# Twelve of sixteen latent heads: value products in three single-pass products, value projections behind the scores, query drain ahead of the rotation's sum

## What was changed

The value product of pairs 0 to 5 (twelve heads) becomes `split_weigh`: for the first three key blocks, values and probabilities are each split into a rounded part and a remainder, and three single-pass products take the place of the float32 product; the fourth block (128 columns) stays float32. To feed it, ACT writes the transposed probabilities rounded (`MPTH`, and the fourth block unrounded into `MPTF`, so four copies where there were three) and rounds the pair's values (`values_hi`, 128 x 768); DVE subtracts for the remainders: `values_lo` (128 x 768, both inputs in SBUF) once per pair, and `turned_lo` (512, 384 and 256 columns, one input in PSUM) once per head. The new buffers lie in tiles 12 to 15 of the outputs. PE waits for the remainders before each of these value products.

The order changes in pairs 1 to 6: PE makes the pair's values right after the scores instead of after the transposition of a; DVE drains them between the row maxima and `normalise`. In pairs 0 to 6 DVE drains `qn` of a before the rotation's sum instead of after it. The values get a chunk of their own (512 columns), ahead of `qr`; the keys' chunk shrinks to 512 columns, so that there are five chunks per pair, still in four slots, and ACT rounds one more chunk before a's copies. At the end of the kernel the DVE instruction over four tiles becomes two over two.

```diff
+SPLIT_PAIRS = 6
     for p in range(MLA_H // 2):
         a, b = 2 * p + 2, 2 * p + 3
+        if p:
+            tokens([f"mv{p}.{half}" for half in range(2)], f"mv{p}", 0, 2 * LORA_K)
         if p < MLA_H // 2 - 1:
             whole(f"qr.{p + 1}", QLORA_K)
             whole(f"qn.{a}", QLORA_K)
-        values = [(f"mv{p}.{half}", f"mv{p}", 0, 2 * LORA_K, 0) for half in range(2)] if p else []
-        ...
+            add((f"kn.{a}", f"kn.{a}", 0, LORA_K), (f"kn.{b}", f"kn.{b}", 0, LORA_K))
             whole(f"qn.{b}", QLORA_K)
 ...
+            def split_weigh(n):
+                out, own = ps[:, 4 + 3 * (n % 2), :], slice(n % 2 * P, n % 2 * P + P)
+                pe.wait_ge(a_pt, (n + FOX_H) * 3 + 3)
+                pe.wait_ge(mv_lo, n // 2 + 1)
+                pe.wait_ge(turned_lo_done, n + 1)
+                for j in range(NT - 1):
+                    bank, col, length = COLS[j]
+                    at = slice(bank * T + col, bank * T + col + length)
+                    pe.matmul(out[:, j * P:T], MVH[:, j, own], MPTH[:, at], start=j == 0, stop=False)
+                    pe.matmul(out[:, j * P:T], MVL[:, j, own], MPTH[:, at], start=False, stop=False)
+                    pe.matmul(out[:, j * P:T], MVH[:, j, own], MPTL[:, at], start=False, stop=False)
+                pe.matmul(out[:, (NT - 1) * P:T], MV[:, NT - 1, own], MPTF[:, :], start=False, stop=True).then_inc(a_o, 1)
 ...
             def mla_pair(p):                                   # PE
                 mla_scores(a)
                 mla_scores(b)
+                if p:
+                    mla_values(p)
                 group(f"qr.{p + 1}", *CQ_)
                 group(f"qn.{a + 2}", *CQ_)
                 mla_turn(a)
-                if p:
-                    mla_values(p)
                 group(f"kn.{a + 2}", *L_)
                 group(f"kn.{b + 2}", *L_)
-                mla_weigh(a)
+                weigh_head(a)
 ...
+            def values_hi(p):                                  # ACT
+                product(f"mv{p}.1")
+                act.activation(MVH[:, 0:NT - 1, :], MV[:, 0:NT - 1, :], ACT.Copy).then_inc(mv_hi, 1)
             def mla_pair(p):
                 mla_exp(a)
                 mla_exp(b)
+                if 0 < p < SPLIT_PAIRS:
+                    values_hi(p)
+                if p:
+                    casts(chunk_of(f"mv{p}.0") + RING)
                 casts(chunk_of(f"qr.{p + 1}") + RING)
                 mla_turned(a)
 ...
+            def turned_lo(n):                                  # DVE
+                for b, length in enumerate((T, 3 * P, 2 * P)):
+                    dve.wait_ge(a_pt, (n + FOX_H) * 3 + b + 1)
+                    ...
             def mla_softmax(p):
                 for h in range(2):
                     row_maxima(2 * p + h + FOX_H, h, 2 + 3 * h)
+                if p:
+                    drain_values(p, 0)
+                    drain_values(p, 1)
                 for h in range(2):
                     normalise(2 * p + h + FOX_H, h, MP[:, h, :])
             def mla_pair(p):
                 mla_softmax(p)
+                if p < SPLIT_PAIRS:
+                    values_lo(p)
                 drain_rope(p + 1)
                 rope(swapped(TURNED, range(4)))
+                drain_q(a + 2)
                 rotated(p + 1)
-                drain_q(a + 2)
-                if p:
-                    drain_values(p, 0)
-                    drain_values(p, 1)
+                if p < SPLIT_PAIRS:
+                    turned_lo(a)
                 drain_k(a + 2)
 ...
                 head_out(a)
+                if p < SPLIT_PAIRS:
+                    turned_lo(b)
                 drain_q(b + 2)
 ...
-            for first, end in ((0, 4), (4, 6), (6, 8)):
+            for first, end in ((0, 2), (2, 4), (4, 6), (6, 8)):
```

More of the change, by code:

```diff
@@ L409, in on_chip_model @@
         TURNED = nc.alloc_sbuf_tensor_at("TURNED", [P, T], F32, offset=sumsq_at)
+        mpt_at = mol_at + MLA_H * T * 4
+        MPTH = over("MPTH", [P, 5 * 2 * P], mpt_at, F32R)
+        MPTL = over("MPTL", [P, 5 * 2 * P], mol_at + 2 * SPLIT_PAIRS * T * 4, F32R)
+        MPTF = over("MPTF", [P, P], mol_at + (2 * SPLIT_PAIRS + 3) * T * 4)
+        MVH = over("MVH", [P, NT, 2 * P], hh_at + 2 * SPLIT_PAIRS * T * 4, F32R)
+        MVL = over("MVL", [P, NT, 2 * P], hh_at + (2 * SPLIT_PAIRS + 2) * T * 4, F32R)
         CKV = nc.alloc_sbuf_tensor_at("CKV", [P, LORA_K, T], F32, offset=mol_at)
@@ L484, in on_chip_model @@
         late_gain = sem("late_gain")
+        mv_hi, mv_lo, turned_lo_done = sem("mv_hi"), sem("mv_lo"), sem("turned_lo_done")
         half_done, half_x, half_sq, half_sum, half_std, half_inv, half_rstd = (
@@ L1197, in mla_pair @@
                 a, b = 2 * p, 2 * p + 1
+                weigh_head = split_weigh if p < SPLIT_PAIRS else mla_weigh
                 mla_scores(a)
                 mla_scores(b)
+                if p:
+                    mla_values(p)
                 group(f"qr.{p + 1}", *CQ_)
@@ L1202, in mla_pair @@
                 mla_turn(a)
[L1203 to L1204 removed]
                 group(f"kn.{a + 2}", *L_)
                 group(f"kn.{b + 2}", *L_)
[L1207 removed]
+                weigh_head(a)
                 mla_turn(b)
                 group(f"qn.{b + 2}", *CQ_)
[L1210 removed]
+                weigh_head(b)
             def last_pair(p):
@@ L1677, in mla_turned @@
             def mla_turned(n):
-                copy_turned(n + FOX_H, 2 + 3 * (n % 2), MPT[:, :])
+                if n >= 2 * SPLIT_PAIRS:
+                    copy_turned(n + FOX_H, 2 + 3 * (n % 2), MPT[:, :])
+                    return
+                B, at = 2 + 3 * (n % 2), (n + FOX_H) * 3
+                act.wait_ge(a_t, at + 1)
+                act.activation(MPTH[:, 0:T], ps[:, B, :], ACT.Copy).then_inc(a_pt, 1)
+                act.wait_ge(a_t, at + 2)
+                act.activation(MPTF[:, :], ps[:, B + 1, 3 * P:T], ACT.Copy)
+                act.activation(MPTH[:, T:T + 3 * P], ps[:, B + 1, 0:3 * P], ACT.Copy).then_inc(a_pt, 1)
+                act.wait_ge(a_t, at + 3)
+                act.activation(MPTH[:, 2 * T:2 * T + 2 * P], ps[:, B + 2, 0:2 * P], ACT.Copy).then_inc(a_pt, 1)
+            def values_hi(p):
+                product(f"mv{p}.1")
+                act.activation(MVH[:, 0:NT - 1, :], MV[:, 0:NT - 1, :], ACT.Copy).then_inc(mv_hi, 1)
             def mla_out(n):
@@ L1720, in _ @@
             query_hi(1)
+            values_hi(0)
             casts(chunk_of("mv0.0") + 3)
@@ L2368, in head_out, with values_lo @@
                                   ).then_inc(m_y, 1)
+            def values_lo(p):
+                dve.wait_ge(mv_hi, p + 1)
+                dve.tensor_tensor(MVL[:, 0:NT - 1, :], MV[:, 0:NT - 1, :], MVH[:, 0:NT - 1, :].bitcast(F32), ALU.subtract
+                                  ).then_inc(mv_lo, 1)
+            def turned_lo(n):
+                for b, length in enumerate((T, 3 * P, 2 * P)):
+                    dve.wait_ge(a_pt, (n + FOX_H) * 3 + b + 1)
+                    at = slice(b * T, b * T + length)
+                    last = dve.tensor_tensor(MPTL[:, at], ps[:, 2 + 3 * (n % 2) + b, 0:length], MPTH[:, at].bitcast(F32),
+                                             ALU.subtract)
+                last.then_inc(turned_lo_done, 1)
             def mla_softmax(p):
```

## The computation

```python
def mla_mixer(h, w_dq, q_norm_g, w_uq, w_out, k_nope, k_rope, v, cos, sin):
    q = (rmsnorm_2(h @ w_dq, q_norm_g) @ w_uq).reshape(b, s_len, MLA_HEADS, MLA_NOPE + MLA_ROPE)
    q_rope = apply_rope(q[..., MLA_NOPE:], cos[:, None, :], sin[:, None, :])
    ...
    sc = (jnp.einsum('bqhd,bkhd->bhqk', qn, k_nope) + jnp.einsum('bqhr,bkr->bhqk', qr, k_rope)) * scale
    sc = jnp.where(kpos[None, :] < (qpos[:, None] // CHUNK + 1) * CHUNK, sc, -jnp.inf)
    p = jax.nn.softmax(sc, axis=-1)
    return jnp.einsum('bhqk,bkhd->bqhd', p, v)          # then  @ w_out
```

## Baseline

| | us |
|---|---|
| median of 3 runs | 2179.95 (2179.41 to 2180.51) |
| the profiled execution, its own time | 2181.31 |
| the profiled execution, span in the profile | 2179.5 |
| PE busy | 2164.7 (99%) |
| DVE busy | 1214.3 (56%) |
| POOL busy | 965.6 (44%) |
| ACT busy | 896.8 (41%) |
| granted TensorE clock | 0.999 of full |

### Profiler output for the unedited kernel

The page is one execution under the profiler, slowest core; times in us unless marked ns, Lnnn a source line. Parts: engine busy times, 40 slices in busy tenths (PEclk is TensorE's granted clock), DMA queues, the critical chain, the costliest instruction groups (busy, mean ns, idle before and its releaser), DMA issues.

```text
span 2179.5 us, 26216 instructions
## 1 busy us (share of the span) xinstructions
PE 2164.7 (99%) x10428; PEld 1773.7 (81%) x10428; DVE 1214.3 (56%) x1714; ACT 896.8 (41%) x1405; POOL 965.6 (44%) x741
## 2 busy tenths in 40 slices
PE   9999999999999999999999999999999999999998
PEld 6887788878888888777888888888888888888887
DVE  4975423478996126775566661177676425666511
ACT  5225422353343234675533332255454434333322
POOL 4434345555565435322554444443222254444442
PEclk9999999999999999999999999999999999999999
DMA  5222223333332323211233323322211233333332
GB/s 184 78 68 68 73 82 97 99 95 97 97 97 92 97 77 104 68 50 61 93 97 97 97 95 97 99 95 68 63 53 48 65 99 97 97 97 97 96 97 87
DMA packets 59097, 191.76 MB, mean 88 GB/s; under 512 B 6592, under 2 KB 8800, under 8 KB 58976
## 3 DMA queue, kind: packets, MB, share of 16 engines
q1 hardware_dynamic: 58976, 190.09, 28.1%
HBM read 187.96 MB, written 2.10 MB: 87 GB/s over the span
## 4 chain that ended last, share of the span: by engine, by line
PE 94%; DVE 3%; DMA 1%; ACT 1%; issue 1%; POOL 0%; SPq 0%; DVEq 0%; ACTq 0%
PE ps L607 27%; PE ps L608 26%; PE ps L609 26%; PE ps L1179 2%; PE ps L1066 1%; PE ps L692 1%; PE ps L693 1%; PE ps L694 1%; PE ps L1057 1%; DMA RAW<-weights 1%; PE ps L1128 1%; DVE TURNED L1758 1%; PE ps L1097 1%; PE ps L784 1%; DVE RT L2356 0%
## 5 line engine op out<-in xcount | busy, mean ns | idle before, releaser
L599 POOL TENSOR_TENSOR WLO<-RAW,WHI 128x512 fp32r<-128x512 f32 (+1 forms) x733 | 963.3, 1338 | 1181.1 <-ACT WHI L1281 1178.2
L1281 ACT ACTIVATE WHI<-RAW 128x1024 fp32r<-128x1024 f32 (+3 forms) x379 | 374.2, 989 | 683.8 <-DMA RAW<-weights 487.0
L607 PE MATMUL ps<-HH,WHI 128*128 128x512 f32 x1194 | 470.8, 394 | 0.8 <-POOL WLO L599 0.8
L609 PE MATMUL ps<-HH,WLO 128*128 128x512 f32 x1194 | 465.0, 389 | 0.0
L608 PE MATMUL ps<-HL,WHI 128*128 128x512 f32 x1194 | 464.9, 389 | 0.0
L1761 DVE SCALAR_TENSOR_TENSOR CV<-U,PAR,CV 128x512 f32<-128x512 f32 x264 | 301.6, 1159 | 27.9 <-ACT CV L1530 22.9
L607 PEld LDWEIGHTS ps<-HH,WHI 128*128 128x128 f32 x1194 | 224.2, 188 | 52.7 <-issue 3.8
L608 PEld LDWEIGHTS ps<-HL,WHI 128*128 128x128 f32 x1194 | 224.3, 188 | 47.6 <-issue 2.2
L609 PEld LDWEIGHTS ps<-HH,WLO 128*128 128x128 f32 x1194 | 224.2, 188 | 46.8
L607 PE MATMUL ps<-ACTH,WHI 128*128 128x512 f32 (+1 forms) x550 | 209.5, 381 | 0.0
L609 PE MATMUL ps<-ACTH,WLO 128*128 128x512 f32 (+1 forms) x550 | 209.3, 381 | 0.0
(11 more groups left out here) (350 smaller groups left out, 3254.9 us busy)
## 6 DMA issues: line engine op xcount, KB each, us to landing
RAW<-weights SPq DMA_DIRECT2D x288, 512.0 KB, 3.5
RAW<-weights SPq DMA_DIRECT2D x56, 384.0 KB, 3.1
RAW<-weights SPq DMA_DIRECT2D x29, 256.0 KB, 2.6
RAW<-weights SPq DMA_DIRECT2D x8, 320.0 KB, 2.8
outT<-X SPq DMA_DIRECT2D x8, 256.0 KB, 2.2
X<-xT SPq DMA_DIRECT2D x3, 512.0 KB, 8.7
X<-xT SPq DMA_DIRECT2D x2, 256.0 KB, 3.3
RESET<-resets SPq DMA_DIRECT2D x1, 512.0 KB, 9.0
```

The source lines that it names most:

```text
L599: pool.tensor_tensor(WLO[:, slot, w], RAW[:, slot, w], WHI[:, slot, w].bitcast(F32), ALU.subtract).then_inc(w_lo, 1)
L607: pe.matmul(out, wh, hh, start=first, stop=False)
L609: return pe.matmul(out, wl, hh, start=False, stop=last)
L1281: act.activation(WHI[:, slot, 0:cols], RAW[:, slot, 0:cols], ACT.Copy).then_inc(w_hi, 1)
```

## Expected

PE, 94% of the chain, was taken as the bound. Pairs 1 to 5 +3.0, pair 0 +0.3, pair 6 nothing and the last stage -0.15 gave +3.1 on the 2179.95 median: 2183 us, range 2175.5 to 2188.

## Measured

The edit hardly moved the run time (+0.13%).

The changed kernel takes 2183.55 us (median of 20 runs, 2181.91 to 2185.61); the kernel before took 2180.32 beside it (20 runs, 2179.41 to 2182.34). The ratio is 1.0013, 95% interval 1.0007 to 1.0019: slower by some 2.8 us (the medians are 3.2 apart), which is more than nothing and less than 0.2%. The profiled span went from 2179.5 to 2181.8 us, at a granted clock of 0.999 in both.

The account below looks back on a forecast made before the run.

Parts of the forecast that it names:

- the cover case: Rival: POOL's pieces meet DVE's PSUM reads, so no new PE wait appears; -6.5 us, about 2173.5; chance 0.17.
- The products: PE's split value products in pairs 0 to 5: 0.37 us saved per head, 4.4 us for twelve heads.
- Values behind the scores: PE's values moved behind the scores find their banks drained, saving 0.33 us per pair in pairs 1 to 6.
- The walk: DVE's chain through one pair, without POOL: `QNF` done at 12.45 us after b's scores, `turned_lo` at 14.55.
- POOL's price: POOL pieces beside DVE's SBUF-only reads delay DVE by 1.7 us per pair, between nothing and 2.4.
- The new waits: PE in pairs 1 to 5: second keys wait 0.76 us for `QNF`, a's value product 0.7 for `turned_lo`, restarts included.
- b's product: PE's wait at head b's value product: 0.2 us per pair, bounds nothing to 0.5, as about every second pair is hit.
- a cushion of 2.9: At head b, DVE was taken to stand idle 2.9 us ahead of each output's remainder.
- The pairs: Net per pair: +0.6 us in each of pairs 1 to 5 (+3.0), +0.3 in pair 0, nothing in pair 6.
- a sign of being wrong: Pairs over 32.5 us were named as one sign that the forecast is wrong.
- The tail: Last stage, two DVE instructions over two tiles for one over four: -0.15 us, bounds -0.5 to +0.1.
- The third rival: `QNF` drained ahead of the sum brings nothing: the two waits add up the same, result as forecast; no chance given.

Follow-up runs that it names:

- e4: Changed kernel with no head split (float32 value products throughout), keeping the new order and last stage: 2179.85 us, ratio 0.9998 to the kernel before.
- e2: Changed kernel with ACT rounding the next values' chunk after a's copies instead of ahead of them: 2183.23 us, ratio 1.0014 to the kernel before.
- e7: Changed kernel with e9's two ACT moves and e6's two DVE moves together: 2174.62 us, ratio 0.9973 to the kernel before.
- e6: Changed kernel with a's `turned_lo` ahead of the rotation's sum and b's ahead of the remainder of a's output: 2184.93 us, ratio 1.0021 to the kernel before.
- e5: Kernel before with only the last stage changed, two DVE instructions over two tiles for one over four: 2179.19 us, ratio 0.9994 to the kernel before.
- e1: Changed kernel with `normalise` of head a moved ahead of the value drains on DVE: 2182.77 us, ratio 1.0012 to the kernel before.
- e8: Changed kernel without DVE's `values_lo` and `turned_lo`, same number of PE products, for timing alone: 2176.78 us, ratio 0.9985 to the kernel before.
- e9: Changed kernel, ACT only: next values' chunk rounded after a's copies (except pair 0), next `qn` chunk after b's: 2177.26 us, ratio 0.9988 to the kernel before.
- e3: Changed kernel with the rotation's sum put ahead of the `QNF` drain again: 2185.05 us, ratio 1.0022 to the kernel before.

## Afterwards

### Why the prediction was right

It gave 2183, +3.1; measured are 2183.55, +2.8 by the ratio and +3.2 by the medians. The mechanism held: the products save what was priced, and DVE, held up by POOL, gives it back as two waits of PE. That the number is so close is in part luck, since the spans of the two traces differ by 2.3 only. (The range's lower end, 2175.5, is called half of the cover case, which would be 2176.7; nothing hangs on it.) Step by step:

- **The products.** 0.37 per head forecast; b's product went from 2.15 to 1.79, 0.36. The row's price of the float32 product held, so the saving is 0.36 and not 0.52, my estimate from the four passes of "FP8 and Floating Point Precision" of the Trainium skill, section TensorE Precision Notes, at the single-pass price.
- **Values behind the scores.** 0.33 forecast, 0.39 measured in pair 4, 0.07 of which is the restart after the transposition, which now falls on the keys (2.82 without a wait for 2.75). e4 adds what the prediction had only for the split kernel: a `QNF` wait comes with the reordering alone.
- **The walk.** `QNF` was to be done 14.15 after b's scores and was at 14.08 (1632.43 - 1618.35); `turned_lo` at 16.25, was at 16.07. `values_lo` took 0.95 (0.96 by the slope) and held DVE for 0.86 (0.9).
- **POOL's price.** 1.7 forecast, 1.81 measured, and of the forecast's kind: `RT` +0.37, `TURNED` +1.44, while `QRS`, `QNF` and `turned_lo`, which read PSUM, kept their 0.69 and 1.48. e2 shows the third piece by itself: without it `TURNED` took 3.21, 1.00 less.
- **The new waits.** 0.76 and 0.7 forecast, 1.46. In pair 4 the second keys started 2.05 after the first, without a wait 1.46 or so (e2, e7), and the product 2.09 after them for 1.36: 0.59 + 0.73, with the restart of 0.09 inside the product 1.41.
- **b's product.** 0.2 on average forecast; pair 1 lost 0.40 and pair 5 0.49, the others nothing, 0.18. The number held, its reason only in part. I counted on a cushion of 2.9 ahead of the outputs' remainders, but that mean takes in b's outputs and one wait of 10.6; ahead of a's output, pair 4 of the kernel before has 1.20 (the row below). After the change DVE has no idle time there between `QNF` of a and b's remainder, which ends at 1640.81, 0.85 ahead of PE (1641.66 in its timeline). In pair 5 a piece under `KNL`, which I had named, used that up (2.39 for 1.29); in pair 1 it was a wait of 0.94 for ACT's copy of a's output, which I had not. The mistake about the cushion made e6 miss, and cost e2 about half of what it gained at a.

```profile
1637.39 0.69 DVE L2367 TENSOR_TENSOR MOL<-ps,MOH 128x512 fp32r<-128x512 f32 x1 [1.20 <-ACT MOH L1683]
```

- **The pairs.** +0.6 for each of pairs 1 to 5, +3.0; measured +2.81 together, but from -0.32 to +1.30. Pair 1 of before held 1.1 of waits that the change happened to miss, and pair 3 of after holds one of 0.9 for `MOL` at b's scores (L1176 in the waits), behind a chunk that landed late ahead of ACT's copy of that output. I forecast neither; they nearly cancel, by luck. Pair 3, at 32.75, is also past the 32.5 that I had named as a sign of being wrong, by that wait and not by DVE's chain. Pair 0 came out at +0.04 for +0.3, which its own scatter hides: its 1.1 us wait of the earlier trace rows, on which I built, was 0.5 in e5's trace. Pair 6 came out at -0.08 for 0.
- **The tail.** This term was mis-sized: -0.15 forecast with -0.5 as its bound, -0.49 measured. I had the end follow DVE's last instruction. In both traces the last four transfers land some 0.75 apart (2176.82, 2177.61, 2178.38, 2179.11 before; 2179.09, 2179.84, 2180.61, 2181.36 after), so the end follows the first of them, which is issued 0.72 after DVE's last stage begins (2176.92) where it was 1.25 (2174.66).
- **The third rival** (the drain ahead of the sum brings nothing) holds in the split pairs 1 to 5, and in pair 0 for the waits, which add up to no more than before; it fails in pair 6, where `QNF` is all that is waited for. Of the 223.45 - 221.25 = 2.2 us, 0.6 are pair 6's; 1.5 are pair 0's and came with the granted clock of 0.50 behind PE's longer single stop, which neither the rival nor the forecast had.

Not settled: which transfers land late enough to make the single waits of about 1 us at b's scores (pair 3 in after, e1 and e8, pair 1 in e7). They stand in differing pairs, one of 0.5 in the kernel before too, and no run here was made to move them. Nor is it settled why the stretches ahead of the latent-attention pairs differ between profiled runs: e7's span is no shorter than e9's (2174.2 and 2174.1) with pairs shorter by 1.9, because its pairs begin 2.0 later (1486.60 and 1484.64). The profiled execution of e7 is the slowest of its eight (2176.00), that of e9 the fastest of its eleven (2175.90). So spans of one run compare whole kernels to about 2 us, and the medians are used for that.

### What to carry to other kernels

Shortening PE's work pays only as far as the engine that feeds it stays ahead, so walk that engine's instructions from the last common start and note where its idle time is used up: past that point every delay goes through. When two engines get in each other's way on SBUF, the same work costs 0 or 6 us by where its pieces fall; put them beside the other's PSUM reads, or under work that nobody waits for yet, and follow a moved piece, and what then comes earlier, to the next consumer before calling it a gain. Where a wait grew, read the granted clock behind it before blaming the wait alone (e2 and e3, pair 0). Price a multi-pass product by its own row.

### What the runs showed of the hardware

- POOL's pieces and DVE's SBUF reads lengthen each other, both ways. DVE: `RT` 0.69 to 1.06, the sum 0.68 to 1.69 when it came 0.15 after a piece began, `KNL` x2 1.28 to 2.39. POOL: a 512-column piece beside `TURNED` took 1.66 (1628.80), and at the head of the next pair, where DVE was idle or read PSUM:

```profile
1645.18 1.28 POOL L606 TENSOR_TENSOR WLO<-RAW,WHI 128x512 fp32r<-128x512 f32 x1 [4.51 <-ACT WHI L1303]
```

- One input in PSUM was enough to be spared: `turned_lo` took 1.47 to 1.49 in all 84 places of the seven kernels that have it, with up to 1.5 us of POOL pieces beside it or none.
- The last four output transfers of 256 KB landed 0.72 to 0.80 us apart, with issues 0.41 to 0.54 apart before and 0.60 in after and e5.
- Behind a stop of PE of 3.35 us (e2, pair 0) the granted clock was 0.50 from 1515.00 to 1518.50, behind one of 1.80 (e3, pair 0) from 1505.00 to 1508.00. At that level (1.2 GHz) a product of 512 columns took 0.43 for 0.23, and b's whole product 3.44 for 1.79.
